# Taking the first two weight panels of an eight-core decoder layer in one interleaved pass

## The chip, the cores and the metric

The kernel runs on the 8 cores of one Trainium2 chip. Each core computes 256 of the 2,048 positions of the sequence with all the weights, and no core talks to another. The time is the device time of the slowest core, in microseconds (us).

## The reference

One layer of a decoder, in float32. The residual stream x (2048 x 1024) goes through one input projection; its columns are the inputs of three groups, and the groups' outputs go through one output projection:

```python
(c_a, c_glu, c_gate, g_u, g_v, g_gate, xq, x_gate) = split(x @ w_in + b_in)
y_conv = silu(layernorm(causal_conv31(c_a * sigmoid(c_glu))))      # 768 channels
y_gmlp = gelu(g_u) * (causal 128x128 mixing of layernorm(gelu(g_v)) + bs)
y_xatt = softmax(q @ k.T / sqrt(128)) @ v                          # k, v = mem @ w_kv + b_kv, 256 memory rows
y = concat(y_conv * silu(c_gate), y_gmlp * silu(g_gate), y_xatt * silu(x_gate)) @ w_out + b_out
x = layernorm(2 ** 0.25 * x + y)
```

Every product is made in three matmuls, since each operand is split in a high part (a cast to float32r) and a low part (what the cast left out): high x high, high x low and low x high.

## The kernel before, in words

The weights are cut into 34 panels of 1 MB (128 partitions x 8 blocks of 128 rows x 256 columns): 26 of the input projections in the order glu0, a0, glu1, a1, glu2, a2, k0, k1, q0, q1, ..., then 8 of the output projection. A panel goes through four steps. SP loads it into one of three stages (`w_stage`, `load_w`, the DMA issue on L313). ACT casts it to its high half (`weight_hi`, L554). GpSimd (POOL) and VectorE (DVE) each write a part of its low half (`weight_lo`, L718 and L781), cut by `piece`: POOL has 3/8 of panels 0 to 4 and 7/8 of panels 5 to 25. Then TensorE (PE) multiplies it (`project`): a panel of the first six takes 48 matmuls of 288 positions (two chunks of 24), a later one 48 of 256. SP loads panel j when both low halves of panel j - 3 are written, ACT casts it when panel j - 3 is multiplied.

The first panels come in pieces, so that the work can start with a part of a panel: `PIECES` gives how many of the 8 row blocks each piece has, and x comes in the same pieces as panel 0. A chunk of a panel below 6 has a bank of its own out of banks 4, 5 and 6, in turn, and waits until the chunk three before it is read.

Panels k0, k1 and the two of `mem_v` have the memory as their other operand: SP loads it whole (1 MB, L333), ACT casts it in two halves (L672), POOL subtracts one half (L735) and DVE the other (L936). PE asks for both (`mem_split`) ahead of panel 6. The rows of biases (1 MB when spread over 128 partitions, L336) are first read in `mix_bias` (L944), at panel 10.

Each engine works its instructions off in the order in which they are written, and that order is by hand. DVE, beside the low halves, does the convolution: 186 taps (L847, L849, L853), which `tap_plan` spreads over panels 2 to 23.

## Time and profile before

| | |
|---|---|
| median of 2 runs | 246.56 us (246.55 to 246.57) |
| the profiled execution's own time | 247.22 us, of which its slowest core, core 4, spans 245.5 us |
| spans of the 8 cores | 238.9 to 245.5 us |
| PE busy | 219.4 us (89%), 1584 matmuls |
| DVE busy | 203.1 us (83%), 355 instructions |
| POOL busy | 153.4 us (62%), 64 instructions |
| ACT busy | 113.2 us (46%), 142 instructions |
| DMA | 43.38 MB, mean 177 GB/s, queue q1 52.9% of 16 engines |
| longest lines of the chain | PE banks L362 33%, DMA w_stage<-in_weights 17%, DVE banks L853 9% |

Times of a row are microseconds from the start of that core's span. Busy time of PE does not say that PE works at its peak, and an engine's busy time may hold a wait that the profile does not show as one.

### The profile page before, as it was taken

The page shows a single profiled execution, that of the slowest core. Times are in us where ns is not written, and L with a number is a line of the kernel's source. Part 1 is how long each engine was busy: PE and PEld are TensorE (multiplying, and loading weights), DVE is VectorE, ACT ScalarE, POOL GpSimd, SP SyncE. Part 2 cuts the span into 40 slices and gives each one's busy share as a digit, 9 for nine tenths or more (in the row PEclk, how much of TensorE's full clock was granted, in tenths as well). Part 3 has the DMA queues.
Part 4 walks back from the last instruction along what each step waited for, and adds up shares of the span by engine and source line. Part 5 has one row for each costly group of instructions (what it writes and reads, how often), then busy time and mean ns, then how long its engine had stood idle before and what let it go on. Part 6 is the DMA issues. An engine that isn't in the chain of part 4 may idle for free.

```text
span 245.5 us, 3980 instructions; the slowest of 8 cores (238.9 to 245.5 us)
## 1 busy us (share of the span) xinstructions
PE 219.4 (89%) x1584; PEld 208.2 (85%) x1584; DVE 203.1 (83%) x355; ACT 113.2 (46%) x142; POOL 153.4 (62%) x64
## 2 busy tenths in 40 slices
PE   7399899889999979999999977999999969946990
PEld 7399899879999979999999977999998857735880
DVE  2362669199999999999999999999999379896485
ACT  4445653273646448877515546643451066630010
POOL 2253789099898656697662884799866174790031
PEclk9779999999999999999999999999999997995998
DMA  6999599947554534444405342398409957200022
GB/s 98 311 217 323 176 276 304 322 152 291 208 175 171 194 151 174 171 172 174 171 0 191 153 171 99 120 336 304 175 23 240 288 220 255 89 0 0 0 85 85
DMA packets 8642, 43.38 MB, mean 177 GB/s; under 512 B 944, under 2 KB 2096, under 8 KB 4272
## 3 DMA queue, kind: packets, MB, share of 16 engines
q1 hardware_dynamic: 8624, 43.13, 52.9%
q8 instruction: 12, 0.20, 0.3%
q14 instruction: 6, 0.05, 0.1%
HBM read 42.08 MB, written 1.05 MB: 176 GB/s over the span
## 4 chain that ended last, share of the span: by engine, by line
PE 40%; DVE 21%; DMA 20%; POOL 7%; ACT 5%; issue 4%; SPq 1%; DVEq 0%; ACTq 0%
PE banks L362 33%; DMA w_stage<-in_weights 17%; DVE banks L853 9%; POOL w_split L718 7%; DVE w_split L781 4%; ACT w_split L554 4%; DMA x_stage<-in_x 3%; PE banks L497 2%; PE banks L498 2%; PE banks L499 2%; PE banks L455 1%; DVE x_lo L791 1%; DVE conv_in L1001 1%; DVE mix_bias L944 1%; DVE k_split L816 1%
## 5 line engine op out<-in xcount | busy, mean ns | idle before, releaser
L718 POOL TENSOR_TENSOR w_split<-w_stage,w_split 128x1792 fp32r<-128x1792 f32 (+5 forms) x43 | 133.2, 3108 | 64.4 <-ACT w_split L554 64.3
L362 PE MATMUL banks<-x_hi,w_split 128*128 128x256 f32 (+1 forms) x512 | 94.6, 283 | 4.5 <-POOL w_split L718 1.6
L362 PEld LDWEIGHTS banks<-x_hi,w_split 128*128 128x128 f32 x512 | 79.7, 188 | 5.1 <-POOL w_split L718 1.8
L554 ACT CAST w_split<-w_stage 128x2048 fp32r<-128x2048 f32 (+3 forms) x43 | 66.5, 1550 | 33.2 <-DMA w_stage<-in_weights 27.9
L362 PE MATMUL banks<-x_lo,w_split 128*128 128x256 f32 (+1 forms) x256 | 72.3, 282 | 0.0
L853 DVE SCALAR_TENSOR_TENSOR banks<-conv_in,columns,banks 128x256 f32<-128x256 f32 x168 | 68.6, 477 | 0.0
L781 DVE TENSOR_TENSOR w_split<-w_stage,w_split 128x256 fp32r<-128x256 f32 (+5 forms) x43 | 46.5, 1088 | 24.7 <-ACT w_split L554 24.7
L362 PEld LDWEIGHTS banks<-x_lo,w_split 128*128 128x128 f32 x256 | 48.1, 188 | 0.0
L497 PE MATMUL banks<-w_split,y_split 128*128 128x512 f32 (+1 forms) x70 | 28.2, 403 | 7.3 <-issue 5.4
L498 PE MATMUL banks<-w_split,y_split 128*128 128x512 f32 (+1 forms) x70 | 27.4, 391 | 0.0
L499 PE MATMUL banks<-w_split,y_split 128*128 128x512 f32 (+1 forms) x70 | 27.3, 390 | 0.0
L388 PE MATMUL banks<-x_hi,w_split 128*128 128x288 f32 x96 | 22.2, 320 | 4.6 <-POOL w_split L718 4.6
L497 PEld LDWEIGHTS banks<-w_split,y_split 128*128 128x128 f32 x70 | 14.0, 199 | 10.9 <-issue 5.8
L388 PEld LDWEIGHTS banks<-x_hi,w_split 128*128 128x128 f32 x96 | 17.4, 209 | 5.5 <-issue 3.0
L362 PE MATMUL banks<-w_split,x_hi 128*128 128x256 f32 x96 | 16.7, 278 | 0.0
L499 PEld LDWEIGHTS banks<-w_split,y_split 128*128 128x128 f32 x70 | 14.0, 200 | 2.8
L498 PEld LDWEIGHTS banks<-w_split,y_split 128*128 128x128 f32 x70 | 14.2, 202 | 2.5
L723 POOL TENSOR_TENSOR rstd<-var_eps,neg_half 128x2 f32<-128x2 f32 (+1 forms) x4 | 3.5, 874 | 19.6 <-DVE var_eps L1048 15.9
L388 PE MATMUL banks<-x_lo,w_split 128*128 128x288 f32 x48 | 15.2, 317 | 0.0
L362 PEld LDWEIGHTS banks<-w_split,x_hi 128*128 128x128 f32 x96 | 14.5, 188 | 0.0
L913 DVE TENSOR_TENSOR y_split<-y_t,y_split 128x512 fp32r<-128x512 f32 x8 | 13.4, 1680 | 0.1
L362 PE MATMUL banks<-w_split,x_lo 128*128 128x256 f32 x48 | 13.3, 277 | 0.0
(103 smaller groups left out, 254.3 us busy)
## 6 DMA issues: line engine op xcount, KB each, us to landing
w_stage<-in_weights SPq DMA_DIRECT2D x31, 1024.0 KB, 5.4
w_stage<-in_weights SPq DMA_DIRECT2D x6, 256.0 KB, 6.8
out_rows<-in_out_rows SPq DMA_DIRECT2D x1, 1536.0 KB, 9.8
w_stage<-in_weights SPq DMA_DIRECT2D x2, 512.0 KB, 12.1
mem_stage<-in_mem SPq DMA_DIRECT2D x1, 1024.0 KB, 11.5
y_t<-in_bias_rows SPq DMA_DIRECT2D x1, 1024.0 KB, 14.7
residual<-in_x_rows SPq DMA_DIRECT2D x1, 1024.0 KB, 9.3
out_y<-residual SPq DMA_DIRECT2D x4, 256.0 KB, 2.0
```

The lines of the kernel that those rows point to most:

```text
L362: m = pe.matmul(dst, w, v, start=(n == 0), stop=(n == len(terms) - 1))
L388: m = pe.matmul(bank_of(j, c), panel[:, a, k, c * P:(c + 1) * P], xs[b][:, k, :], start=(k == 0 and (a, b) == (0, 0)), stop=(k == KD - 1 a ...
L455: m = pe.transpose(dst[:, c, mc * OWN + t * P:mc * OWN + (t + 1) * P], probs[:, i, c * T + t, mc * P:(mc + 1) * P], ident[:])
L497: pe.matmul(d, yh, wh, start=(n == first_n and c == 0), stop=False)
L498: pe.matmul(d, yh, wl, start=False, stop=False)
L499: m = pe.matmul(d, yl, wh, start=False, stop=(n == last_n and c == 1))
L554: act.copy(whl[:, j % WR, 0, e], wstage[:, j % WR, e]).then_inc(w_hi, 1)
L718: pool.tensor_tensor(whl[:, j % WR, 1, e], wstage[:, j % WR, e], whl[:, j % WR, 0, e].bitcast(F32), ALU.subtract).then_inc(w_lo_pool, 1)
L723: pool.tensor_tensor(rstd[:, n:n + width], ve[:, n:n + width], neg_half[:, 0:width], ALU.pow).then_inc(ln_rstd, 1)
L781: dve.tensor_tensor(whl[:, j % WR, 1, e], wstage[:, j % WR, e], whl[:, j % WR, 0, e].bitcast(F32), ALU.subtract).then_inc(w_lo_dve, 1)
L853: dve.scalar_tensor_tensor(even_sum[:] if k == TAPS - 1 else acc[k % 2], src, w, acc[k % 2], ALU.mult, ALU.add).then_inc(tap_done, 1)
L913: dve.tensor_tensor(y_part(1, n), y_pair(n), y_part(0, n).bitcast(F32), ALU.subtract).then_inc(y_split, 1)
```

## The change

The first two panels (glu0 and a0) are stored together, row block by row block: block 0 of panel 0, block 0 of panel 1, block 1 of panel 0 and so on. They come in six pieces, four of one row block and two of two, beside the same pieces of x, into stages 0 and 1 seen as one. ACT casts each piece at once for both panels, DVE alone writes their low halves, and PE multiplies each piece by both panels, into the four banks 4, 5, 6 and 3. Panel 2 now comes in four pieces and panel 3 in two. The memory comes in two halves with a panel after each, and the rows of biases in three parts behind panels 7, 8 and 9. ACT casts the memory's halves one panel later than before (the second two panels later), and POOL and DVE subtract at panel 4, not 3. (The packing of the weights on the host, and a dozen lines that only name a part's own semaphore, are left out below.) The banks of later panels are counted anew; each panel from 6 on still waits for the one three before it.

```diff
@@ -101,10 +102,13 @@
     WR = 3
-    PIECES = {0: (1, 1, 2, 2, 1, 1), 1: (2, 2, 2, 2), 2: (4, 4)}
+    PIECES = {0: (1, 1, 1, 1, 2, 2), 2: (2, 2, 2, 2), 3: (4, 4)}
     XQ = len(PIECES[0])
-    pieces_of = lambda j: len(PIECES[j]) if j in PIECES else 1
+    pieces_of = lambda j: len(PIECES[j]) if j in PIECES else int(j != 1)
     pieces_to = lambda j: sum(pieces_of(i) for i in range(j + 1))
+    pool_pieces_to = lambda j: pieces_to(j) - pieces_to(0)
     k_piece = lambda j, n: slice(sum(PIECES[j][:n]), sum(PIECES[j][:n + 1]))
...
@@ -190,6 +194,7 @@
         bs_bc, bv_bc, bmv_bc = bias_bc[:, 0:DC], bias_bc[:, DC:2 * DC], bias_bc[:, 2 * DC:2 * DC + DX]
+        BIAS_PARTS = (slice(0, DC), slice(2 * DC, 2 * DC + DX), slice(DC, 2 * DC))
         b_in_col = lambda c: cols[:, c:c + 1]
...
@@ -216,12 +221,17 @@
         def bank_of(j, c=0):
+            n = 2 * j + c
+            if n < 4:
+                return PS[:, (4, 5, 6, 3)[n], 0:XW]
             if j < 6:
-                return PS[:, 4 + (2 * j + c) % 3, 0:XW]
-            return PS[:, 4 + (j - 6) % 3, :].rearrange("p (c s) -> p c s", c=2)
-        out_bank = lambda t, half: PS[:, ((6, 4), (5, 7))[t][half], :]
+                return PS[:, 4 + (n - 4) % 3, 0:XW]
+            return PS[:, 4 + (j - 4) % 3, :].rearrange("p (c s) -> p c s", c=2)
+        out_bank = lambda t, half: PS[:, ((5, 6), (4, 7))[t][half], :]
+        stage_two = wstage[:, 0:2, :].rearrange("p j (x e) -> p (j x e)", x=KD).rearrange("p (k j e) -> p j k e", k=KD, j=2)
+        split_two = lambda part, k: whl[:, 0:2, part, :].rearrange("p j (k e) -> p j k e", k=KD)[:, :, k, :]
         quarter_bank = lambda q: out_bank(0, q)[:, 0:QUARTER]
...
@@ -230,11 +240,12 @@
         x_landed = [sem(f"x{n}_landed") for n in range(XQ)]
-        mem_landed, rows_landed = sem("memory_landed"), sem("residual_landed")
+        mem_landed, rows_landed = [sem(f"memory{n}_landed") for n in range(2)], sem("residual_landed")
         w_landed = [sem(f"w_landed{s}") for s in range(WR)]
...
         cols_landed, ws_landed = sem("columns_landed"), sem("ws_landed")
-        bias_landed, out_rows_landed = sem("bias_rows_landed"), sem("out_rows_landed")
+        bias_landed = [sem(f"{what}_bias_rows_landed") for what in ("mix", "memory_v", "v")]
+        out_rows_landed = sem("out_rows_landed")
         stored = sem("out_stored")
...
@@ -294,6 +305,9 @@
             return (sig_ready if kind == "glu" else h_raw), 2 * p + n % 2 + 1
+        def chunk_before(n):
+            return n - 4 if n < 7 else n - 3
         def pair_released(u):
...
@@ -310,31 +324,41 @@
                 e = piece(j, n)
-                sp.dma_start(wstage[:, j % WR, e], weights[j][:, e]).then_inc(landed(j, n)[0], 16)
+                sp.dma_start(wstage[:, j % WR, e], weights[j - 2][:, e]).then_inc(landed(j, n)[0], 16)
             def load_w(j):
                 if j >= WR:
-                    sp.wait_ge(w_lo_pool, pieces_to(j - WR))
                     sp.wait_ge(w_lo_dve, pieces_to(j - WR))
+                    sp.wait_ge(w_lo_pool, pool_pieces_to(j - WR))
                 for n in range(pieces_of(j)):
...
                 sp.dma_start(x_stage[:, k, :], x[:, k, :]).then_inc(x_landed[n], 16)
-                load_piece(0, n)
-            for n in range(pieces_of(1)):
-                load_piece(1, n)
+                at = slice(k.start * 2 * PC, k.stop * 2 * PC)
+                sp.dma_start(wstage[:, 0:2, :].rearrange("p j e -> p (j e)")[:, at],
+                             first_two[:, at]).then_inc(landed(0, n)[0], 16)
+            for n in range(pieces_of(2)):
+                load_piece(2, n)
                 if n == 1:
                     sp.dma_start(cols[:], columns).then_inc(cols_landed, 16)
-            for j in range(2, 6):
+            for j in (3, 4):
                 load_w(j)
-            sp.dma_start(mem_stage[:], mem).then_inc(mem_landed, 16)
+            sp.dma_start(mem_stage[:, 0:KH, :], mem[:, 0:KH, :]).then_inc(mem_landed[0], 16)
+            load_w(5)
+            sp.dma_start(mem_stage[:, KH:KD, :], mem[:, KH:KD, :]).then_inc(mem_landed[1], 16)
+            load_w(6)
             sp.dma_start(ws_nat[:], ws).then_inc(ws_landed, 16)
-            sp.dma_start(bias_bc, bias_rows.rearrange("o e -> (o e)").partition_broadcast(P)).then_inc(bias_landed, 16)
-            for j in range(6, IN):
+            load_w(7)
+            for j in range(8, 8 + len(BIAS_PARTS)):
+                e = BIAS_PARTS[j - 8]
+                sp.dma_start(bias_bc[:, e], bias_rows[:, e].rearrange("o e -> (o e)").partition_broadcast(P)).then_inc(
+                    bias_landed[j - 8], 16)
+                load_w(j)
+            for j in range(8 + len(BIAS_PARTS), IN):
                 load_w(j)
...
@@ -366,6 +390,20 @@
                 return [(w(a, k), v(b, k)) for k in range(steps) for a, b in ((0, 0), (0, 1), (1, 0))]
+            def first_two_panels():
+                for n in range(XQ):
+                    pe.wait_ge(x_split, n + 1)
+                    pe.wait_ge(w_lo_dve, n + 1)
+                    for j in range(2):
+                        panel = whl[:, j, :, :].rearrange("p h (k e) -> p h k e", k=KD)
+                        for c in range(2):
+                            for k in range(KD)[k_piece(0, n)]:
+                                for a, b in ((0, 0), (0, 1), (1, 0)):
+                                    m = pe.matmul(bank_of(j, c), panel[:, a, k, c * P:(c + 1) * P], (x_hi, x_lo)[b][:, k, :],
+                                                  start=(k == 0 and (a, b) == (0, 0)), stop=(k == KD - 1 and a == 1))
+                            if n == XQ - 1:
+                                m.then_inc(half_done if c == 0 else panel_done, 1)
             def project(j):
...
@@ -373,16 +411,12 @@
                     for n in range(pieces_of(j)):
-                        if j == 0:
-                            pe.wait_ge(x_split, n + 1)
-                        pe.wait_ge(w_lo_pool, pieces_to(j - 1) + n + 1)
+                        pe.wait_ge(w_lo_pool, pool_pieces_to(j - 1) + n + 1)
                         pe.wait_ge(w_lo_dve, pieces_to(j - 1) + n + 1)
                         for c in range(2):
-                            if n == 0 and 2 * j + c >= 3:
-                                pe.wait_ge(*chunk_released(2 * j + c - 3))
+                            if n == 0:
+                                pe.wait_ge(*chunk_released(chunk_before(2 * j + c)))
                             for k in range(KD)[k_piece(j, n)]:
...
@@ -399,17 +433,13 @@
                     for c in range(2):
-                        n = 2 * j + c
-                        if n >= 3:
-                            pe.wait_ge(*chunk_released(n - 3))
+                        pe.wait_ge(*chunk_released(chunk_before(2 * j + c)))
                         m = product(bank_of(j, c), three(lambda a, k: panel[:, a, k, c * P:(c + 1) * P],
...
                     return
-                for b in {6: (3, 4), 7: (4, 5), 8: (5,)}.get(j, (j - 3,)):
-                    pe.wait_ge(*bank_released(b))
+                pe.wait_ge(*bank_released({6: 4, 7: 5, 8: 5}.get(j, j - 3)))
                 for c in range(2):
...
@@ -548,6 +579,11 @@
         def _(act):
+            def hi_of_two(n):
+                k = k_piece(0, n)
+                act.wait_ge(*landed(0, n))
+                act.copy(split_two(0, k), stage_two[:, :, k, :]).then_inc(w_hi, 1)
             def hi_piece(j, n):
...
@@ -648,28 +684,21 @@
                 x_hi_piece(n)
-                hi_piece(0, n)
-            for n in range(pieces_of(1)):
-                hi_piece(1, n)
-                if n == 1:
-                    act.wait_ge(cols_landed, 16)
-                    evacuate(0)
+                hi_of_two(n)
+            weight_hi(2)
+            act.wait_ge(cols_landed, 16)
             for j in range(IN):
...
                 else:
-                    if j == 0:
-                        weight_hi(2)
-                    else:
-                        evacuate(j)
+                    evacuate(j)
                     weight_hi(j + WR)
-                if j == 2:
-                    act.wait_ge(mem_landed, 16)
-                    for k in (slice(0, KH), slice(KH, KD)):
-                        act.copy(mem_parts[:, 0, k, :], mem_stage[:, k, :]).then_inc(mem_hi, 1)
+                if j in (3, 4):
+                    k = slice((j - 3) * KH, (j - 2) * KH)
+                    act.wait_ge(mem_landed[j - 3], 16)
+                    act.copy(mem_parts[:, 0, k, :], mem_stage[:, k, :]).then_inc(mem_hi, 1)
                 elif j == 6:
...
@@ -727,10 +756,9 @@
                                pattern=[[-1, P]], channel_multiplier=1).then_inc(idr, 1)
-            for j in range(WR):
-                weight_lo(j)
+            weight_lo(2)
             for j in range(IN):
-                if j == 3:
+                if j == 4:
                     pool.wait_ge(mem_hi, 1)
...
@@ -775,6 +803,12 @@
         def _(dve):
+            def lo_of_two(n):
+                k = k_piece(0, n)
+                dve.wait_ge(w_hi, n + 1)
+                dve.tensor_tensor(split_two(1, k), stage_two[:, :, k, :], split_two(0, k).bitcast(F32),
+                                  ALU.subtract).then_inc(w_lo_dve, 1)
             def lo_piece(j, n):
...
@@ -921,9 +955,8 @@
                 x_lo_piece(n)
-                lo_piece(0, n)
-            for j in range(1, WR):
-                weight_lo(j)
+                lo_of_two(n)
+            weight_lo(2)
             dve.wait_ge(cols_landed, 16)
...
@@ -931,7 +964,7 @@
                     tap(g, k)
-                if j == 3:
+                if j == 4:
                     dve.wait_ge(mem_hi, 2)
...
@@ -977,10 +1010,7 @@
                     y_lo(2)
-                if j == 1:
-                    weight_lo(WR)
-                if j > 0:
-                    weight_lo(j + WR)
+                weight_lo(j + WR)
                 for g, k in taps[len(taps) // 2:]:
```

On SP, the issues from panel 1's third piece (before), or panel 2's first (now), up to the first loads behind panel 6; `in_mem` is the memory, `in_ws` the mixing weights of the gMLP group, `in_bias_rows` the biases. Before:

```order
L330 DMA columns<-in_columns 128x269
L313 DMA w_stage<-in_weights 128x512 x2
L313 DMA w_stage<-in_weights 128x1024 x2
L313 DMA w_stage<-in_weights 128x2048 [waits w_lo_by_vector,w_lo_by_gpsimd] x3
L333 DMA mem_stage<-in_mem 128x2048
L334 DMA ws_rows<-in_ws 128x768
L336 DMA y_t<-in_bias_rows 128x2048
L313 DMA w_stage<-in_weights 128x2048 [waits w_lo_by_vector,w_lo_by_gpsimd] x20
```

Now:

```order
L327 DMA w_stage<-in_weights 128x512 x2
L327 DMA w_stage<-in_weights 128x1024 [waits w_lo_by_gpsimd,w_lo_by_vector]
L327 DMA w_stage<-in_weights 128x1024
L327 DMA w_stage<-in_weights 128x2048 [waits w_lo_by_gpsimd,w_lo_by_vector]
L350 DMA mem_stage<-in_mem 128x1024
L327 DMA w_stage<-in_weights 128x2048 [waits w_lo_by_gpsimd,w_lo_by_vector]
L352 DMA mem_stage<-in_mem 128x1024
L327 DMA w_stage<-in_weights 128x2048 [waits w_lo_by_gpsimd,w_lo_by_vector]
L354 DMA ws_rows<-in_ws 128x768
L327 DMA w_stage<-in_weights 128x2048 [waits w_lo_by_gpsimd,w_lo_by_vector]
```

What stood in one block of three loads ahead of panel 6 now stands with a panel load between each two, and no biases come ahead of panel 7.

On ACT, around the cast of the memory (`mem_split`), from the evacuation of glu1 on; `sigmoid_or_v` is the evacuation of a glu panel. Before:

```order
L554 CAST w_split<-w_stage 128x2048 [waits w_landed1,panel_done]
L580 ACTIVATE sigmoid_or_v<-banks,columns 128x288 [waits first_chunk_done]
L580 ACTIVATE sigmoid_or_v<-banks,columns 128x288 [waits panel_done]
L554 CAST w_split<-w_stage 128x2048 [waits w_landed2,panel_done]
L672 CAST mem_split<-mem_stage 128x1024 [waits memory_landed]
L672 CAST mem_split<-mem_stage 128x1024
L554 CAST w_split<-w_stage 128x2048 [waits w_landed0,panel_done]
L580 ACTIVATE sigmoid_or_v<-banks,columns 128x288 [waits conv_in_unmasked,first_chunk_done]
```

Now:

```order
L616 ACTIVATE sigmoid_or_v<-banks,columns 128x288 [waits first_chunk_done]
L616 ACTIVATE sigmoid_or_v<-banks,columns 128x288 [waits panel_done]
L590 CAST w_split<-w_stage 128x2048 [waits w_landed2,panel_done]
L590 CAST w_split<-w_stage 128x2048 [waits w_landed0,panel_done]
L701 CAST mem_split<-mem_stage 128x1024 [waits memory0_landed]
L616 ACTIVATE sigmoid_or_v<-banks,columns 128x288 [waits conv_in_unmasked,first_chunk_done]
L616 ACTIVATE sigmoid_or_v<-banks,columns 128x288 [waits panel_done]
L590 CAST w_split<-w_stage 128x2048 [waits w_landed1,panel_done]
```

The two halves of the memory's cast stood together ahead of the cast of panel 6. Now the first stands behind the cast of panel 6, and the second behind the evacuation of panel 4 and the cast of panel 7.

On DVE, around the memory's low half, `banks<-conv_in` are taps of the convolution. Before:

```order
L936 TENSOR_TENSOR mem_split<-mem_stage,mem_split 128x1024 [waits mem_hi_ready]
L781 TENSOR_TENSOR w_split<-w_stage,w_split 128x256 [waits w_hi_ready]
L853 SCALAR_TENSOR_TENSOR banks<-conv_in,columns,banks 128x256 [waits tap_done] x9
L781 TENSOR_TENSOR w_split<-w_stage,w_split 128x256 [waits w_hi_ready]
L853 SCALAR_TENSOR_TENSOR banks<-conv_in,columns,banks 128x256 [waits tap_done] x5
```

Now:

```order
L887 SCALAR_TENSOR_TENSOR banks<-conv_in,columns,banks 128x256 [waits tap_done] x4
L815 TENSOR_TENSOR w_split<-w_stage,w_split 128x256 [waits w_hi_ready]
L887 SCALAR_TENSOR_TENSOR banks<-conv_in,columns,banks 128x256 [waits tap_done] x9
L969 TENSOR_TENSOR mem_split<-mem_stage,mem_split 128x1024 [waits mem_hi_ready]
L815 TENSOR_TENSOR w_split<-w_stage,w_split 128x256 [waits w_hi_ready]
```

Nine taps and a panel's low half now stand ahead of the memory's low half, which is directly behind them and ahead of the low half of panel 7.

## Rows read from the trace of the kernel before

**Rows 1.** Cores view: span and mean granted TensorE clock of three cores.
```profile
core 4: 245.5 us, clock 0.963
...
core 6: 239.5 us, clock 0.970
core 7: 244.4 us, clock 0.956
```

**Rows 2.** Windows, core 4: stretch, length, PE, PEld, DVE, ACT, POOL busy, clock, DMA share, GB/s.
```profile
0.00:4.00 4.00, 2.75 (x13) 2.75 (x14) 0.53 (x2) 1.92 (x3) 0.74 (x7) 1.00 0.48 84
4.00:8.00 4.00, 2.40 (x13) 1.99 (x12) 0.98 (x3) 0.92 (x3) 0.52 (x1) 1.00 0.89 179
8.00:12.00 4.00, 1.90 (x7) 1.62 (x7) 1.88 (x4) 2.71 (x5) 1.48 (x2) 0.59 0.99 339
12.00:16.00 4.00, 4.00 (x19) 4.00 (x20) 4.00 (x8) 2.58 (x7) 3.18 (x5) 0.56 1.01 280
16.00:20.00 4.00, 4.00 (x33) 4.00 (x32) 0.73 (x2) 1.76 (x4) 0.34 (x2) 1.00 1.00 206
```

**Rows 3.** Timeline, PE, core 4: start, length, work, count, idle before and releaser.
```profile
9.03 0.58 PE L388 MATMUL banks<-x_hi,w_split 128*128 128x288 f32 x1 [2.63 <-POOL w_split L718]
...
11.88 0.58 PE L388 MATMUL banks<-x_hi,w_split 128*128 128x288 f32 x1 [1.07 <-POOL w_split L718]
...
25.77 0.40 PE L388 MATMUL banks<-x_hi,w_split 128*128 128x288 f32 x1 [0.89 <-POOL w_split L718]
...
49.66 0.40 PE L362 MATMUL banks<-x_hi,w_split 128*128 128x288 f32 x1 [1.42 <-ACT sigmoid_or_v L580]
...
53.64 0.62 PE L362 MATMUL banks<-mem_split,w_split 128*128 128x256 f32 x3 [0.54 <-POOL w_split L718]
```

**Rows 4.** Timeline, ACT, core 4: an early cast, then memory, panel 6 and glu2.
```profile
9.46 0.67 ACT L601 CAST x_hi<-x_stage 128x576 fp32r<-128x576 f32 x1 [1.14 <-DMA x_stage<-in_x]
...
39.22 2.00 ACT L672 CAST mem_split<-mem_stage 128x1024 fp32r<-128x1024 f32 x2 [3.30 <-DMA mem_stage<-in_mem]
47.31 1.90 ACT L554 CAST w_split<-w_stage 128x2048 fp32r<-128x2048 f32 x1 [6.09 <-DMA w_stage<-in_weights]
49.11 0.89 ACT L580 ACTIVATE sigmoid_or_v<-banks,columns 128x288 f32<-128x288 f32 x2
```

**Rows 5.** Timeline, SP, core 4: the last load issued ahead of panel 6's.
```profile
28.62 1.06 SPq L336 DMA_DIRECT2D y_t<-in_bias_rows  x1
```

**Rows 6.** Timeline, POOL, core 4: low halves of the memory and of three panels.
```profile
40.35 2.42 POOL L735 TENSOR_TENSOR mem_split<-mem_stage,mem_split 128x1024 fp32r<-128x1024 f32 x1
49.29 12.55 POOL L718 TENSOR_TENSOR w_split<-w_stage,w_split 128x1792 fp32r<-128x1792 f32 x3 [6.52 <-ACT w_split L554]
```

**Rows 7.** Timeline, DVE, core 4: low halves of panels and of the memory.
```profile
10.84 0.48 DVE L781 TENSOR_TENSOR w_split<-w_stage,w_split 128x320 fp32r<-128x320 f32 x1
...
28.60 1.49 DVE L781 TENSOR_TENSOR w_split<-w_stage,w_split 128x1280 fp32r<-128x1280 f32 x1 [1.06 <-ACT w_split L554]
...
41.85 2.00 DVE L936 TENSOR_TENSOR mem_split<-mem_stage,mem_split 128x1024 fp32r<-128x1024 f32 x1
...
59.35 2.77 DVE L781 TENSOR_TENSOR w_split<-w_stage,w_split 128x256 fp32r<-128x256 f32 x1
```

**Rows 8.** Timeline, PE: panel 6 and the wait for mix_bias; cores 6, 7, 4.
```profile
49.72 6.52 PE L362 MATMUL banks<-mem_split,w_split 128*128 128x256 f32 x54
87.18 1.65 PE L362 MATMUL banks<-k_split,q_probs_v_split 128*128 128x256 f32 x12 [1.37 <-DVE mix_bias L944]
...
52.43 3.79 PE L362 MATMUL banks<-mem_split,w_split 128*128 128x256 f32 x31 [0.56 <-POOL w_split L718]
...
90.80 1.42 PE L362 MATMUL banks<-k_split,q_probs_v_split 128*128 128x256 f32 x10 [1.38 <-DVE mix_bias L944]
```

**Rows 9.** Timeline, PE: the last wait of the output projection, cores 6 and 4.
```profile
216.46 0.76 PE L497 MATMUL banks<-w_split,y_split 128*128 128x512 f32 x1 [5.34 <-issue]
...
222.94 0.77 PE L497 MATMUL banks<-w_split,y_split 128*128 128x512 f32 x1 [5.35 <-issue]
```

26 lines of the change are left out of this document (16 added, 10 removed).

## The prediction

> **What bounds the kernel now.** I read the cores view first. The slowest core is core 4 with 245.5 us; core 7 spans 244.4 and core 6 only 239.5 [rows 1]. So a change must be priced on the late cores. The sum is made against the profiled execution's own 247.22 us (the span and 1.7 us around it), which is 0.66 above the median of 246.56; the difference that comes out is taken off the median.
>
> The timeline of PE on core 4 shows that PE is the bound nearly throughout: after 11.88 us it idles only where a row names a wait [rows 3]. At the start it works six matmuls, waits 2.63 us, works six, waits 1.07, and then runs through the first two panels, which have 96 matmuls, until 24.88; it waits 0.89 for panel 2. The windows show the price of these waits: the granted clock is 0.59 in 8 to 12 us and 0.56 in 12 to 16, so some 6.8 us at its lower level, 1.2 GHz, after a stretch of mostly idle PE [rows 2]. Next come 1.42 us in the middle of panel 5 and 0.54 ahead of panel 6 [rows 3]. Their cause stands on ACT: it waited 6.09 us for the weights of panel 6, cast them at 47.31, and only then evacuated glu2, which PE needed [rows 4]. These weights queued behind the memory, the mixing weights and the biases, the last of them issued at 28.62 [rows 5].
>
> Does time won at panel 6 last? Core 6 starts panel 6 3.92 us ahead of core 4 (49.72 and 53.64) and comes out of the wait for mix_bias 3.62 ahead (87.18 and 90.80), both after an equal wait of 1.37 or 1.38 [rows 3, 8]. So yes: behind panel 6 the engines keep their distances and the shift passes through. A further 2.86 us between these cores arise at the end, since the last wait of the output projection is over 6.48 apart [rows 9]; the change does not touch that.
>
> **Terms of the change.** A matmul of 288 positions at full clock: 25.77 to 48.24 are three and a half panels, 168 matmuls, so 0.134 us each and 6.42 a panel [rows 3].
>
> *First two panels.* A piece of one row block is now 147 KB of x and 262 KB of weights. By the windows, core 4 had moved 0.34 MB after 4 us, 1.05 after 8, 2.41 after 12 and 3.53 after 16 [rows 2]. A landing lags behind that: x of the third piece, with which 0.85 MB were asked for, was cast at 9.46, when by the sums the core had moved 1.5 [rows 2, 4]. The new second block completes 0.82 MB, so it lands at about 9.3. The cast is taken as 0.6 us (0.67 for 576 columns [rows 4]); DVE's low half of 512 is between 0.48 for 320 and 1.49 for 1280, by interpolation 0.68 [rows 7]; with a hop between engines PE starts block 1 at 10.8. Block 0, twelve matmuls of 1.6 us, is done by then. From 10.8 PE should not starve: the 12 matmuls of a block take 1.6 us or more, and at 339 GB/s [rows 2] a block needs 1.2. The last piece: 3.28 MB are moved at 15.1, land by 16.6, are cast and subtracted in 1.0 and 1.2, and leave 24 matmuls, 3.2 us: 22.0, hidden behind PE. That DVE does all low halves there (1,536 more columns, 1.6 us) is hidden too: it was busy 7.4 of the first 16 us [rows 2].
>
> Before, 84 matmuls took from 11.88 to 24.88, 13.0 us, of which 11.3 are their full-clock time and 1.7 the low clock's. Now 84 remain at 10.8. If the low clock ends where it did (15.5 us by the windows' shares), it covers 4.7 us and not 3.6, and costs 1.7 x 4.7 / 3.6, or 2.2. The two panels are then done at 24.3; if the stretch is half as long, at 23.4. I take 24.1. Panel 2 landed behind them long ago and the 0.89 goes: panel 2 starts at **24.1, not 25.77: 1.7 us won.**
>
> *The late weights of panel 6.* The biases and the mixing weights, 1.44 MB, are no longer ahead of them; at the 280 GB/s of 12 to 16 us [rows 2] that is 5.1 us of the 6.09 that ACT waited. The last 1.0 comes from the order: half of the memory is now asked for ahead of panel 5, whose load waits for a stage, and so fills a pause of the queue. What ACT may still wait, PE would not notice, as its own request comes 8 us behind that of ACT. So 1.42 and 0.54 go: with the term above **3.6 us**, and PE would ask for panel 6 at 24.1 + 4 x 6.42 = 49.8.
>
> *The memory's second half.* This is what is late next. Panel 4 ends at T = 24.1 + 3 x 6.42 = 43.4. ACT then evacuates one chunk of glu2 (0.45, [rows 4]), casts panel 7 (1.9), then the second half (1.0): T + 3.4. But the low half of panel 7 reached POOL one cast earlier, at T + 2.4, and takes 4.2 us (12.55 for three, [rows 6]), until T + 6.6. DVE's subtraction of the memory does not run beside that: before, it began at 41.85 while POOL's ran from 40.35 to 42.77, and took 2.00, to 43.85, 1.08 behind POOL's end; and a 256-column one began at 59.35 and took 2.77, to 62.12, 0.28 behind POOL's end at 61.84 [rows 6, 7]. So the second half is ready at T + 6.6 + 1.1 = T + 7.7 = 51.1, and PE, which asked at 49.8, waits 1.4. If panel 6's own cast is a microsecond late, POOL is too: then 51.8. I take 51.2 against 53.64: **2.4 us won**. Bounds: 0 if POOL's instruction comes behind DVE's, 2.1 if both delays add.
>
> Behind that wait on DVE stand the low half of panel 7 and the taps, on ACT nothing; the low half of panel 7 took DVE its turn behind panel 6's start before too, and the nine taps that moved ahead of the wait are done while DVE has nothing else, so the taps come no later to PE.
>
> *Free edits.* The biases, 1.05 MB, now come with panels 8 to 10. A panel and its third of them need 5.0 us at 280 GB/s, and PE takes 5.7 for a panel of 256 columns (6.42 x 256 / 288): hidden, by stages that are loaded ahead; if that cover went, a wait of 1.2 us, a third's time. The other numbering of banks keeps every distance of three panels.
>
> The other late core: core 7 starts panel 6 at 52.43 [rows 8]; if it also starts at 51.2, it spans 243.2. So core 4 at 243.1 has company, and little more can be won on the slowest core. **Sum: 247.22 - 2.3 = 244.9 in the profiled execution, 244.3 as the median.**
>
> The Trainium skill (DMA: Bandwidth & Descriptors, Bandwidth) speaks against the cut transfers: batch to 1 MiB or more, with 341 GB/s at 1 MB and 138 at 64 KB. The trace does not bear it out in the stretch with the smallest pieces, which moved 339 GB/s; by the rule the start would be some 3 us slower, and its outcome is the third rival below.
>
> **The rivals.** *No block on DVE*: POOL gets its instruction later than DVE, or the second half is cast early. Then PE starts panel 6 at 49.8, 3.9 us won: 242.7. For it: nothing but chance in the order of two engines 1 us apart; against it both rows above. *The end of the late cores heals*: the 2.86 us that core 4 loses late come from transfers, which may fall otherwise when all cores arrive together: 244.3 - 2.8 = 241.5. For it: core 6 lacks them. Against: the same bytes are asked for at the same place. *The pieces come slower* (slower than before): the windows fall to 206 GB/s in 16 to 20 us [rows 2]; if that rate holds from 8 us on, the remaining 2.2 MB take 10.8 us, land at 20.3, and the two panels end at 25.7 with the casts and the last 24 matmuls; the memory's half (panel 6's cast late as well) then ends at 25.7 + 19.3 + 8.4 = 53.4, or, with PE idle longer and the low clock lasting 3.4 us more (1.6), 55.0: up to 1.4 us lost, 247.9. It decides where the last piece lands later than 20 us. *The first block's wait vanishes* (x and weights early, clock never low): 22.0, and panel 6 at 49.1 even with the block: 4.5 won, 242.0.
>
> **How the numbers follow.** The forecast 244.3 has a chance of 0.50 (243.3 to 245.3 by its bounds), no block 0.15, the healed end 0.12, slow pieces 0.15, the early start 0.08. The range takes in all but the far ends: 241.2 to 247.2. Two per cent is 4.9 us, about what a measurement can tell from no change: faster than 241.6 needs two of the gains together or the healed end at its best, 0.13; slower than 251.5 needs a transfer fault that no row shows, 0.03; within, 0.84.
>
> **What would show it.** In the new profile: PE's wait behind its first block near 2 us and ending near 10.8; panel 2 starting near 24.1 without a wait; the cast of panel 6 no longer behind a DMA; ahead of panel 6 a wait of 1.4 us for the memory's low half, whose DVE instruction is about 4 us long for 1.1 of work; the mix_bias wait unchanged at 1.38. Wrong it would be if the low clock lasts longer, or if the slowest core is one whose end got worse.

## The result: slower, 257.85 us against 246.56

The changed kernel takes 257.85 us (median of 11 executions, 252.81 to 269.82) and the kernel before 246.56 (median of 10, 245.54 to 247.83). The ratio of the comparable executions is 1.0314, with a 95% interval of 1.026 to 1.0369: slower, where 244.3 was forecast with a range of 241.2 to 247.2. That ratio takes only the four shortest executions of the changed kernel; the eight in which every core had a granted clock of 0.94 or more took 252.81 to 259.12, with a median of 256.45, 4% above. In some executions of any kernel here the cores of a die show a granted clock of 0.80 to 0.91 and come out some per cent later; the times, spans and counts of cores below leave out what is under 0.94, unless they say otherwise.

The profiled execution took 254.54 us. The cores view, as in [rows 1]:

```profile
core 1: 252.1 us, clock 0.964
core 2: 241.3 us, clock 0.968
core 3: 252.8 us, clock 0.957
core 4: 250.8 us, clock 0.957
...
core 7: 250.4 us, clock 0.970
```

The loss is not spread evenly. Core 2 is at 241.3, as fast as a core of before; four cores are over 250, where none was over 245.5. Over all executions 46 of 86 cores spanned over 247.5 us, and of the kernel before 0 of 318 in the later comparisons.

**The start went better than forecast.** The windows of core 4, columns as in [rows 2]:

```profile
8.00:12.00 4.00, 4.00 (x22) 3.94 (x21) 2.30 (x4) 2.60 (x5) 0.00 (x0) 1.00 1.01 266
12.00:16.00 4.00, 3.14 (x24) 2.90 (x22) 2.61 (x4) 2.42 (x4) 0.00 (x0) 1.00 1.00 371
```

PE is busy for the whole of 8 to 12 us, where it was busy for 1.9 before. The column of the clock says 1.00, but the matmuls say otherwise. Until 10.84 us one follows the other by 0.24 us, as before in the stretch with a clock of 0.50; only then by 0.13:

```profile
6.54 0.58 PE L402 MATMUL banks<-x_hi,w_split 128*128 128x288 f32 x1 [1.08 <-DVE w_split L809]
...
9.88 0.45 PE L402 MATMUL banks<-x_lo,w_split 128*128 128x288 f32 x1
...
11.92 0.29 PE L402 MATMUL banks<-x_lo,w_split 128*128 128x288 f32 x1
...
16.21 0.37 PE L402 MATMUL banks<-x_hi,w_split 128*128 128x288 f32 x1 [1.07 <-DVE w_split L809]
```

So the low clock was there, from 6.54 to 10.84, for 18 matmuls. What went is the wait for the second block: none on this core. The two windows moved 2.55 MB together, and the same two moved 2.48 before [rows 2]. The rows of PE on core 4 that answer to [rows 3, 8]:

```profile
22.64 0.29 PE L422 MATMUL banks<-x_hi,w_split 128*128 128x288 f32 x1
...
30.84 0.37 PE L422 MATMUL banks<-x_hi,w_split 128*128 128x288 f32 x1 [1.69 <-DVE conv_in L834]
...
50.57 5.70 PE L386 MATMUL banks<-mem_split,w_split 128*128 128x256 f32 x48 [0.46 <-DVE mem_split L969]
57.47 2.75 PE L386 MATMUL banks<-mem_split,w_split 128*128 128x256 f32 x22 [1.20 <-DVE conv_in L834]
63.64 0.35 PE L386 MATMUL banks<-x_hi,w_split 128*128 128x256 f32 x1 [0.47 <-POOL w_split L747]
70.36 0.35 PE L386 MATMUL banks<-x_hi,w_split 128*128 128x256 f32 x1 [0.88 <-POOL w_split L747]
98.05 2.93 PE L386 MATMUL banks<-k_split,q_probs_v_split 128*128 128x256 f32 x12 [8.32 <-DVE mix_bias L977]
```

Panel 2 starts at 22.64 and not at 25.77, and panel 6 at 50.57 and not at 53.64: 3.1 us won. Then it turns. From panel 6 to the other side of mix_bias this core takes 47.5 us, and took 37.2 before [rows 3, 8]. Of these 10.3 us, 9.5 are named by the rows: 1.20, 0.47, 0.88, and 8.32 where 1.38 stood. The core passes mix_bias 7.25 us late. Behind the wait the granted clock is 0.50 until 103 us, and by 152.85 the core is 9.96 us late. The rest comes back near the end, where the wait of 1.97 us at 201.89 and the low clock behind it are absent: 250.8 against 245.5.

**Two kinds of core.** Cores 1, 3 and 4 wait 8.3 us for mix_bias. The other five wait 1.4 or 1.5 there, but 3.3 to 4.3 us ahead of panel 6. Core 7, in the timeline of PE and, from 52 us, the windows:

```profile
55.84 4.39 PE L386 MATMUL banks<-mem_split,w_split 128*128 128x256 f32 x19 [4.31 <-DVE mem_split L969]
...
95.85 1.68 PE L386 MATMUL banks<-k_split,q_probs_v_split 128*128 128x256 f32 x12 [1.46 <-DVE mix_bias L977]
```

```profile
52.00:56.00 4.00, 0.16 (x1) 0.19 (x2) 4.00 (x2) 1.46 (x1) 4.00 (x2) 0.80 0.97 196
56.00:60.00 4.00, 4.00 (x19) 4.00 (x20) 4.00 (x2) 0.00 (x0) 4.00 (x2) 0.50 0.16 43
```

It asked at 51.53, but starts panel 6 3.4 us later than before. And the wait costs a second time: the granted clock is 0.50, that is 1.2 GHz, in the next 4 us, with 19 matmuls in them. From there to mix_bias passed are 40.0 us where [rows 8] and the core's row of before (89.59) give 37.2; on the other four it took 38.6 to 40.0.

### The profile page after: what moved, and what is told of

It is laid out like the page before. It is cut to its first block, busy times and chain, and to the rows that moved or that the text cites. A ratio compares the mean times of both kernels' runs of the same rounds, so it can differ in the third digit from the quotient of the medians.

```text
span 252.8 us, 3970 instructions; the slowest of 8 cores (241.3 to 252.8 us)
## 1 busy us (share of the span) xinstructions
PE 219.8 (87%) x1584; PEld 209.0 (83%) x1584; DVE 215.9 (85%) x354; ACT 113.2 (45%) x141; POOL 146.8 (58%) x57
## 4 chain that ended last, share of the span: by engine, by line
PE 45%; DVE 28%; DMA 7%; POOL 6%; ACT 6%; issue 4%; SPq 2%; DVEq 0%; ACTq 0%
PE banks L386 35%; DVE w_split L815 9%; DVE banks L887 8%; POOL w_split L747 6%; DMA w_stage<-in_first_two 4%; ACT w_split L590 3%; DMA w_stage<-in_weights 3%; PE banks L422 3%; PE banks L527 2%; PE banks L528 2%; PE banks L529 2%; DVE y_split L947 2%; SPq L339 1%; ACT gate_tmp L679 1%; DVE mem_split L969 1%
## 5 line engine op out<-in xcount | busy, mean ns | idle before, releaser
L747 POOL TENSOR_TENSOR w_split<-w_stage,w_split 128x1792 fp32r<-128x1792 f32 (+4 forms) x36 | 126.6, 3525 | 78.6 <-ACT w_split L590 78.5
L386 PE MATMUL banks<-x_hi,w_split 128*128 128x256 f32 (+1 forms) x480 | 88.2, 282 | 4.5 <-POOL w_split L747 3.0
L590 ACT CAST w_split<-w_stage 128x2048 fp32r<-128x2048 f32 (+2 forms) x36 | 61.8, 1718 | 32.2 <-DMA w_stage<-in_weights 20.1
L386 PE MATMUL banks<-x_lo,w_split 128*128 128x256 f32 (+1 forms) x240 | 67.6, 282 | 0.0
L815 DVE TENSOR_TENSOR w_split<-w_stage,w_split 128x256 fp32r<-128x256 f32 (+4 forms) x36 | 49.6, 1388 | 10.8 <-ACT w_split L590 10.8
L386 PEld LDWEIGHTS banks<-x_lo,w_split 128*128 128x128 f32 x240 | 45.1, 188 | 0.0
L527 PE MATMUL banks<-w_split,y_split 128*128 128x512 f32 (+1 forms) x70 | 27.1, 387 | 5.2 <-issue 5.2
L528 PE MATMUL banks<-w_split,y_split 128*128 128x512 f32 (+1 forms) x70 | 26.7, 381 | 0.0
L529 PE MATMUL banks<-w_split,y_split 128*128 128x512 f32 (+1 forms) x70 | 26.6, 380 | 0.0
L527 PEld LDWEIGHTS banks<-w_split,y_split 128*128 128x128 f32 x70 | 13.6, 195 | 8.0 <-issue 5.6
L402 PE MATMUL banks<-x_hi,w_split 128*128 128x288 f32 x64 | 13.9, 300 | 4.2 <-DVE w_split L809 4.2
L947 DVE TENSOR_TENSOR y_split<-y_t,y_split 128x512 fp32r<-128x512 f32 x8 | 16.7, 2095 | 0.0
L422 PE MATMUL banks<-x_hi,w_split 128*128 128x288 f32 x64 | 14.5, 318 | 2.3 <-DVE conv_in L834 2.3
L529 PEld LDWEIGHTS banks<-w_split,y_split 128*128 128x128 f32 x70 | 13.6, 194 | 2.6
L528 PEld LDWEIGHTS banks<-w_split,y_split 128*128 128x128 f32 x70 | 13.6, 194 | 2.4
```

What stands on the lines that cost most here:

```text
L386: m = pe.matmul(dst, w, v, start=(n == 0), stop=(n == len(terms) - 1))
L402: m = pe.matmul(bank_of(j, c), panel[:, a, k, c * P:(c + 1) * P], (x_hi, x_lo)[b][:, k, :], start=(k == 0 and (a, b) == (0, 0)), stop=(k = ...
L422: m = pe.matmul(bank_of(j, c), panel[:, a, k, c * P:(c + 1) * P], xs[b][:, k, :], start=(k == 0 and (a, b) == (0, 0)), stop=(k == KD - 1 a ...
L527: pe.matmul(d, yh, wh, start=(n == first_n and c == 0), stop=False)
L528: pe.matmul(d, yh, wl, start=False, stop=False)
L529: m = pe.matmul(d, yl, wh, start=False, stop=(n == last_n and c == 1))
```

## The mechanism, read from two cores

DVE and POOL on core 4, in the timeline (start, length; idle and releaser in brackets). DVE's 256-column low half is L815, POOL's is L747; POOL's select of L769 masks the mixing weights. The first POOL row holds the low halves of panels 7 and 8, and panel 7's took 5.06 us.

```profile
49.09 1.23 DVE L969 TENSOR_TENSOR mem_split<-mem_stage,mem_split 128x1024 fp32r<-128x1024 f32 x1 [2.66 <-ACT mem_split L701]
49.17 9.24 POOL L747 TENSOR_TENSOR w_split<-w_stage,w_split 128x1792 fp32r<-128x1792 f32 x2
50.23 4.28 DVE L815 TENSOR_TENSOR w_split<-w_stage,w_split 128x256 fp32r<-128x256 f32 x1
58.35 0.88 POOL L769 TENSOR_SCALAR_AFFINE_SELECT ws_lower<-ws_rows 128x768 f32<-128x768 f32 x1
59.19 4.07 POOL L747 TENSOR_TENSOR w_split<-w_stage,w_split 128x1792 fp32r<-128x1792 f32 x1
59.95 3.60 DVE L815 TENSOR_TENSOR w_split<-w_stage,w_split 128x256 fp32r<-128x256 f32 x1
67.96 2.30 DVE L815 TENSOR_TENSOR w_split<-w_stage,w_split 128x256 fp32r<-128x256 f32 x1
74.88 1.70 DVE L815 TENSOR_TENSOR w_split<-w_stage,w_split 128x256 fp32r<-128x256 f32 x1
81.21 2.53 DVE L815 TENSOR_TENSOR w_split<-w_stage,w_split 128x256 fp32r<-128x256 f32 x1
...
92.47 3.96 POOL L747 TENSOR_TENSOR w_split<-w_stage,w_split 128x1792 fp32r<-128x1792 f32 x1 [3.08 <-ACT w_split L590]
94.36 2.09 DVE L909 TENSOR_SCALAR neg_max<-score_max 128x4 f32<-128x4 f32 x1
```

The same on core 2, where panel 7's took 4.02:

```profile
46.78 8.98 POOL L747 TENSOR_TENSOR w_split<-w_stage,w_split 128x1792 fp32r<-128x1792 f32 x2
47.99 3.89 DVE L969 TENSOR_TENSOR mem_split<-mem_stage,mem_split 128x1024 fp32r<-128x1024 f32 x1
51.81 4.23 DVE L815 TENSOR_TENSOR w_split<-w_stage,w_split 128x256 fp32r<-128x256 f32 x1
60.62 0.42 DVE L815 TENSOR_TENSOR w_split<-w_stage,w_split 128x256 fp32r<-128x256 f32 x1
62.09 4.08 POOL L747 TENSOR_TENSOR w_split<-w_stage,w_split 128x1792 fp32r<-128x1792 f32 x1 [5.32 <-ACT w_split L590]
```

The work of L815 takes 0.42 us (60.62). Where it begins while POOL's subtraction runs, it is done about 0.3 us behind the end of that: 59.95 + 3.60 is 63.55, POOL's end is 63.26. Even a TENSOR_SCALAR of four numbers a partition takes 2.09 us so (94.36), and is through at 96.45, POOL at 96.43. DVE counts as busy meanwhile. By the Trainium skill (SBUF — State Buffer, Who interferes with whom) a DVE instruction with two inputs in SBUF and a GpSimd instruction that reads SBUF exclude each other for a whole instruction, and the one that issues first wins. By that rule the trace agrees, on both sides: where DVE's subtraction of the memory is first by 0.08 us (core 4, 49.09), it is POOL's low half of panel 7 that takes 5.06 us and not 4.02.

The two cores differ in two races. The first is over the memory. On cores 1, 3 and 4 DVE's subtraction of it begins ahead of POOL's low half of panel 7 and is done in 1.2 to 2.1 us. On the other five it begins behind POOL's, takes 3.9 to 5.0, and PE waits for it.

The second race is over panel 8. On core 2, as on all five, POOL then idles (5.32 us in the row of 62.09), since ACT's next cast waits for the delayed PE. DVE begins panel 8's low half at 60.62, 1.5 us ahead of POOL's for panel 9, and loses nothing. Core 4's begins it at 59.95, 0.76 *behind* POOL's, and is held 3.60. From then on it stays a panel behind: the five 256-column subtractions up to mix_bias lose 9.0 us on core 4, the five of core 2 lose 1.9. So the cores that won the first race lost the second here, and those that lost the first were brought back in step by their own wait.

A third wait is new: near 30 us five cores wait 0.8 to 2.3. Core 3 has the longest, in the timelines of ACT, DVE and PE and the windows:

```profile
27.26 1.05 ACT L590 CAST w_split<-w_stage 128x1024 fp32r<-128x1024 f32 x1 [4.75 <-DMA w_stage<-in_weights]
28.41 3.21 DVE L815 TENSOR_TENSOR w_split<-w_stage,w_split 128x640 fp32r<-128x640 f32 x2 [6.32 <-ACT w_split L590]
31.54 0.93 DVE L834 SCALAR_TENSOR_TENSOR conv_in<-banks,columns,sigmoid_or_v 128x288 f32<-128x288 f32 x2
32.20 0.37 PE L422 MATMUL banks<-x_hi,w_split 128*128 128x288 f32 x1 [2.29 <-DVE conv_in L834]
```

```profile
32.00:36.00 4.00, 3.81 (x18) 3.84 (x19) 3.80 (x8) 1.69 (x3) 3.02 (x1) 0.62 0.97 262
```

PE needs a bank whose evacuation stands in DVE's queue behind panel 3's low half, and that waits for its weights. Since PE is three microseconds earlier now, the weights are late. The clock falls here too, to 0.62.

## Experiments

The theories are named in each text on record; a letter is used anew where its theory had changed.

**1. The two parts alone.** `start_only` has the interleaved start, the four banks and the new pieces; memory, mixing weights and biases are loaded, cast and subtracted as before. `parts_only` is the kernel before with the rest of the change:

```diff
+            sp.dma_start(mem_stage[:, 0:KH, :], mem[:, 0:KH, :]).then_inc(mem_landed[0], 16)
+            load_w(5)
+            sp.dma_start(mem_stage[:, KH:KD, :], mem[:, KH:KD, :]).then_inc(mem_landed[1], 16)
+            load_w(6)
...
-                if j == 2:
-                    act.wait_ge(mem_landed, 16)
+                if j in (3, 4):
...
-                if j == 3:
+                if j == 4:
                     dve.wait_ge(mem_hi, 2)
```

> The interleaved start alone: memory, mixing weights and biases are loaded in one block ahead of panel 6 and the memory is split where the kernel before does it. Theory T (turns): the loss comes from the memory's low half and the low halves behind it on DVE, which wait out POOL's instructions once they are out of step; then this kernel has DVE's 256-column low halves as before (about 4.4 us above 0.42 each in sum, up to mix_bias), the mix_bias wait is 1.38 us on every core, and the time is 244 to 247 us. Theory S (start): DVE doing all low halves of two panels and the evacuation of a0 standing behind panel 3's low half cost the time; then 250 us or more. Theory L (loads): cutting the loads made weights late; then 246 to 247, since here nothing behind panel 3 is cut.

Measured: 247.2 us, one execution; 22 of 22 cores spanned 245.6 or less; all eight profiled cores wait 1.4 or 1.5 for mix_bias. At 45.6 to 48.9 us PE waits 0.3 to 2.1 for ACT on seven cores, since panel 6's weights are late as before. So the start does not cost the 10 us; whether it gains a little, one execution cannot tell.

> The kernel before with only the second part of the change: memory and biases loaded in parts, the memory's halves cast at panels 3 and 4 and subtracted at panel 4. T: the memory's low half on DVE meets POOL's low half of panel 7, PE waits 1 to 4 us for it ahead of panel 6, some cores fall out of step with a mix_bias wait of several us: 249 to 256 us. S: 246.6 or less, as the start is the old one. L: 250 or more, with ACT waiting for the DMA of panels 6 to 10.

Measured: 254.46 and 257.5 us; 12 of 27 cores over 247.5; cores 2 to 5 wait 8.3. All of the loss is in this half of the change.

**2. The memory's lateness.** `mem_early` is the changed kernel with the casts of the memory moved to panel 2 and the subtractions to panel 3. `cast_first` leaves them, but ACT casts the second half ahead of panel 7's weights.

> The changed kernel with its loads as they are, but the memory cast at panel 2 and subtracted by POOL and DVE at panel 3, as in the kernel before. T: the PE wait of 4 us ahead of panel 6 goes, the mix_bias wait is 1.38 us on every core, 242 to 246 us. S and L: as the changed kernel, 252 us or more.

Measured: 251.18, 255.1 and 258.57. No core waits for the memory ahead of panel 6 any more, but 4 of 8 wait 8.3 us for mix_bias, and 15 of 30 cores are over 247.5: theory T, which expected 1.38 on every core, missed in this. The lateness of the memory is a cost of its own, not the cause of the other.

> The changed kernel with one step on ACT moved: the second half of the memory is cast ahead of panel 7's weights, not behind them, so that DVE's subtraction can start before POOL's low half of panel 7. T: DVE's memory instruction takes 1.2 us instead of 3.9, PE's wait ahead of panel 6 falls from 4 us to under 1, and the time to 243 to 248 us. S and L: no change from the changed kernel, 252 us or more.

Measured: 251.88 to 262.81, four executions. All profiled cores wait 1.3 to 1.5 for mix_bias, but DVE's subtraction still takes 3.9 us on six cores, behind POOL's of panel 7, and PE waits 3.1 to 3.7. Theory T missed again. The cast was not what made it late: on these six it is done 3.8 to 4.4 us before DVE comes to the subtraction, and there DVE is held.

**3. No low halves on DVE.** POOL writes all 2048 columns of the low halves of panels 6 to 25:

```diff
-        cut = at + (... 7 * width // 8 if j < IN else 6 * width // 8)
+        cut = at + (... 7 * width // 8 if j < 6 else width if j < IN else 6 * width // 8)
...
+                if 6 <= j < IN:
+                    return
```

> The changed kernel, but POOL writes the whole low half of panels 6 to 25 (2048 columns, by 4.07 us for 1792 some 4.65), and DVE none of it (20 instructions less). Theory T (out of step): the 8.3 us wait at mix_bias on some cores comes from DVE's 256-column low halves each waiting out a POOL instruction; without them no core shows it, the mix_bias wait is 1.4 us or less everywhere, and the time falls by 5 us or more, to 244 to 249 us (the memory's low half still waits 4 us). Rival U (DVE is simply late, because the memory's low half and its taps come later): taking 20 short instructions of 0.42 us away wins at most 2.1 us up to mix_bias, so 6 us of wait stay there and the time is 250 us or more.

Measured: 245.19, 246.5, 247.0 and 249.01 us; none of 32 cores over 247.5. The wait for mix_bias is gone. POOL takes 4.63 for a panel where it took 4.07, and a wait of 2.8 us for the split of v appears near 150 us. The wait for the memory ahead of panel 6 has gone too, but for 0.58 us on core 3: on all eight cores DVE comes to it ahead of POOL's panel 7. On core 4, POOL's row and one of DVE's beside it:

```profile
57.14 3.62 DVE L890 SCALAR_TENSOR_TENSOR banks<-conv_in,columns,banks 128x256 f32<-128x256 f32 x9
57.94 4.63 POOL L748 TENSOR_TENSOR w_split<-w_stage,w_split 128x2048 fp32r<-128x2048 f32 x1
```

Nine taps take 0.40 each under a running POOL: with one input in SBUF and one in a bank they are not held. So it is the meeting of DVE's and POOL's subtractions that costs some 10 us. The same edit on the other two kernels:

> The kernel before with the same edit: POOL alone writes the low halves of panels 6 to 25. T: its cores are in step, so only the 4.4 us lost up to mix_bias go from DVE; the 1.38 us wait at mix_bias goes, the waits of PE for POOL behind panel 6 grow by 0.6 each: 244 to 247 us. U: 246 to 248 us.

Measured: 246.74, and 246.08 with one core just under 0.94. Nothing to tell apart from the kernel before: the 1.4 for mix_bias are gone and a wait of 2.8 near 149 us stands where two of 1.6 and 1.5 did.

> The changed kernel with the memory split where the kernel before does it, and POOL alone writing the low halves of panels 6 to 25. T: neither the 4 us wait for the memory nor the 8.3 us wait at mix_bias is there on any core; with the time won at the start and at panel 6, 240 to 245 us. U: as the kernel with the memory early alone, 250 us.

Measured: 244.69, 245.97, 246.49 and 247.09; no core over 245.2. The long waits are gone, but the 240 to 245 of theory T was too hopeful: PE waits 1.3 to 2.7 us near 32 on four cores, for DVE's evacuation.

**4. Late weights as a synchroniser?** In the kernel before, panel 6's weights came late [rows 4], POOL was idle 6.52 us ahead of them [rows 6], and ACT, POOL and DVE began that panel together. My next theory was that the change had lost this. First the changed kernel with its loads in the old order:

```diff
             sp.dma_start(mem_stage[:, KH:KD, :], mem[:, KH:KD, :]).then_inc(mem_landed[1], 16)
-            load_w(6)
             sp.dma_start(ws_nat[:], ws).then_inc(ws_landed, 16)
-            load_w(7)
-            for j in range(8, 8 + len(BIAS_PARTS)):
-                e = BIAS_PARTS[j - 8]
+            for n, e in enumerate(BIAS_PARTS):
                 sp.dma_start(bias_bc[:, e], ...).then_inc(bias_landed[n], 16)
+            for j in range(6, IN):
                 load_w(j)
```

> The changed kernel, with the mixing weights and all three bias parts asked for in a row ahead of panel 6's weights again, as before; the interleaved start, the halves of the memory and their later cast and subtraction stay. Theory T (the late weights of panel 6 make ACT, POOL and DVE start together, and without that the two low halves of each panel fall out of step on some cores): ACT waits 4 us or more for panel 6's weights on every core, DVE's 256-column low halves lose under 7 us up to mix_bias on every core, PE waits 1.3 to 1.5 us for mix_bias, and the time is 245 to 250, by 4 or more under the 254 of the changed kernel. Theory U (the later subtraction of the memory's second half sets the engines out of step, whenever the weights land): two or more cores wait 8.3 us for mix_bias, and the time is 252 to 258.

Measured: 262.94. Refuted. ACT waited 10 us for the weights, and still four of eight cores waited 8.3 us. Core 0, in the timelines of ACT, DVE and POOL (its granted clock was 0.854; cores 2 and 3, at 0.970 and 0.965, show the same):

```profile
46.28 1.90 ACT L586 CAST w_split<-w_stage 128x2048 fp32r<-128x2048 f32 x1 [10.09 <-DMA w_stage<-in_weights]
52.69 3.25 DVE L965 TENSOR_TENSOR mem_split<-mem_stage,mem_split 128x1024 fp32r<-128x1024 f32 x1 [0.51 <-ACT mem_split L697]
64.82 4.06 POOL L743 TENSOR_TENSOR w_split<-w_stage,w_split 128x1792 fp32r<-128x1792 f32 x1
65.57 3.59 DVE L811 TENSOR_TENSOR w_split<-w_stage,w_split 128x256 fp32r<-128x256 f32 x1
```

They did begin panel 6 together, but the memory comes behind it, and the race is lost by 0.75 us.

The other way round, the kernel before with the bias rows in parts (the mixing weights behind panel 6's) and nothing else:

> The kernel before, with one thing of the change: the mixing weights come behind panel 6's and the bias rows in three parts with panels 8 to 10. The memory is loaded in one block, cast and subtracted where it was before. Theory T: ACT's wait for panel 6's weights falls from 6.1 us to under 3, the engines are not set going together any more, and on two or more cores DVE's low halves lose 12 us or more up to mix_bias and PE waits about 8.3 there: 250 to 256. Theory U: the place of the memory's subtraction is as before, so every core stays in step with the wait of 1.38, panel 6 starts up to 2 us earlier and the time is 244.5 to 246.8.

Measured, ten executions: 245.54, 245.64, 245.89 and 246.43 with no core over 247.5, and six from 251.61 to 256.2 with one or two such cores each, 9 of 80 in all. Each theory had one half right. The same program has two outcomes, and which core is late changes from one execution to the next. Its profiled execution holds both: core 5 (the first two rows) and core 7, then PE's wait on each.

```profile
58.38 0.41 DVE L788 TENSOR_TENSOR w_split<-w_stage,w_split 128x256 fp32r<-128x256 f32 x1
58.92 4.06 POOL L725 TENSOR_TENSOR w_split<-w_stage,w_split 128x1792 fp32r<-128x1792 f32 x1 [1.25 <-ACT w_split L561]
...
58.41 4.05 POOL L725 TENSOR_TENSOR w_split<-w_stage,w_split 128x1792 fp32r<-128x1792 f32 x1 [0.51 <-ACT w_split L561]
58.62 4.12 DVE L788 TENSOR_TENSOR w_split<-w_stage,w_split 128x256 fp32r<-128x256 f32 x1
...
87.80 1.65 PE L369 MATMUL banks<-k_split,q_probs_v_split 128*128 128x256 f32 x12 [1.37 <-DVE mix_bias L951]
97.00 1.23 PE L369 MATMUL banks<-k_split,q_probs_v_split 128*128 128x256 f32 x4 [8.32 <-DVE mix_bias L951]
```

Half a microsecond ahead: nothing. A fifth of one behind: 8.3 us. I then read this place on all 72 cores of the nine profiles in which DVE has low halves. On 16 of them DVE's next low half behind POOL's select, that of panel 8, begins while POOL writes panel 9's, and is held (3.56 to 4.25 us). These are the 16 that wait 8.3 us; the other 56 wait 0.4 to 1.6. A long hold alone is not the sign. Where POOL is at the same panel as DVE, holds of 3.6 to 3.9 us (panel 9 on cores 3 and 4 of `cast_first` and core 7 of `parts_only`, panel 10 on core 3 here) leave the wait at 1.4. So do the holds of 4.2 us over panel 7 on the five cores of the changed kernel, where POOL is at panel 8 but idles next.

**5. Forcing the order.** That is a sign, not yet a cause. POOL is made to leave DVE the first place, by a wait that costs nothing where DVE is ahead anyway:

```diff
+                if j == 6:
+                    pool.wait_ge(w_lo_dve, pieces_to(8))
                 weight_lo(j + WR)
```

On the kernel with the bias rows in parts, and once more:

> The kernel with the bias rows in parts alone, and one wait more: POOL begins panel 9's low half only when DVE has done that of panel 8. Without it, 6 of its 10 executions had one or two cores 7 us or more late (251.6 to 256.2) and 4 had none (245.5 to 246.4). Theory V (the race between DVE's low half of panel 8 and POOL's of panel 9 is the cause): no core of any execution is late, the median is 245.3 to 246.6, and no core waits 8.3 us for mix_bias. Theory W (the lost race is only a sign of engines that are late already): DVE is held at the next POOL instruction instead, late cores stay, and the median is 249 or more.

> The kernel with the bias rows in parts and the one forced race, once more. Theory V: no core of an undisturbed execution spans over 247.5 us, where 9 of 80 did without the forced race; 245.3 to 246.6. Theory W: late cores stay, 249 or more.

Measured, both together: none of 28 cores over 247.5; in the two profiles all 16 cores wait 1.4, though only six of these had 0.94 or more. One execution alone counts for the time, at 249.25 and above the expected range with a slowest core of 247.5, so the time is not settled.

On the changed kernel itself:

> The changed kernel itself with the same wait of POOL ahead of panel 9 and nothing else. Theory V: no core waits 8.3 us for mix_bias; the waits of 3.3 to 4.3 us ahead of panel 6 for the memory and of 1 to 2 near 30 us stay, so that the slowest core spans 246 to 250 and the time is 247.5 to 251.5, some 5 under the changed kernel. Theory W: cores with 8.3 us stay, 253 to 258.

Measured: 249.63, one execution, and no core waits 8.3: 0 of 8, where the changed kernel had 3. (Four of these eight were under 0.94, core 4 below at 0.870.) Over all executions 6 of 26 cores are over 247.5, none over 250.5, where 46 of 86 were. Core 4:

```profile
62.10 0.41 DVE L817 TENSOR_TENSOR w_split<-w_stage,w_split 128x256 fp32r<-128x256 f32 x1
62.60 4.07 POOL L747 TENSOR_TENSOR w_split<-w_stage,w_split 128x1792 fp32r<-128x1792 f32 x1 [1.22 <-DVE w_split L817]
```

POOL gave up 1.22 us. PE waits 1.37 for mix_bias and not 8.32: it got back 6.95. The waits ahead of panel 6 stay, 0.7 to 4.6 us, and with them the late cores that are left.

And on the one with the early memory:

> The changed kernel with the memory cast at panel 2 and subtracted at panel 3, and the same wait of POOL ahead of panel 9. Without the wait 12 of 24 cores were late. Theory V: none is late, every core waits 1.3 to 1.6 us for mix_bias, 244.0 to 247.5. Theory W: some cores still wait 8.3 us, 250 to 256.

Measured: 245.29, 246.78, 249.61 and 252.27. Six cores in step, two not: these won the forced race and lost the next one, DVE's panel 9 against POOL's panel 10. Core 5:

```profile
58.29 8.06 POOL L748 TENSOR_TENSOR w_split<-w_stage,w_split 128x1792 fp32r<-128x1792 f32 x2 [1.22 <-DVE w_split L818]
62.62 4.01 DVE L818 TENSOR_TENSOR w_split<-w_stage,w_split 128x256 fp32r<-128x256 f32 x1
95.73 2.50 PE L386 MATMUL banks<-k_split,q_probs_v_split 128*128 128x256 f32 x10 [8.32 <-DVE mix_bias L980]
```

With the four races before mix_bias all forced (`if 6 <= j <= 9`, and `pieces_to(j + 2)`):

> The changed kernel with the memory cast at panel 2 and subtracted at panel 3; POOL begins the low halves of panels 9, 10, 11 and 12 only when DVE has done that of the panel before. Theory V in its wider form (any of these races, once lost, puts DVE a panel behind up to mix_bias): no core waits 8.3 us, where two of eight did with the first race forced alone, and the undisturbed executions are at 244.5 to 246.8. Theory W (DVE is too slow on some cores whatever the order, and POOL now waits for it): the 8.3 us come back as waits of PE for POOL's low halves, 249 or more.

Measured: 247.05 to 249.15, and 1.0067 of before (1.0022 to 1.0112). None of 54 cores is over 247.5 and all eight wait 1.4 or 1.5: the cause holds in its wider form. The times are 0.3 to 2.4 us above the top of what was expected: PE now waits 0.7 to 0.9 for DVE's evacuation near 54 to 59 us on four cores, and 1.0 to 1.8 near 30 on four.

**6. The wait near 30 us, and the best version.** DVE evacuates the second panel's chunks ahead of panel 3's low half:

```diff
-                evacuate(j)
+                if j > 1:
+                    evacuate(j)
...
+                if j == 0:
+                    evacuate(1)
                 weight_lo(j + WR)
```

> The interleaved start alone (memory and biases in one block ahead of panel 6), and DVE evacuates panel a0 ahead of panel 3's low half, not behind it. The PE wait of 0.4 to 1.2 us for conv_in near 29.6 us goes on every core. If the start is what costs time there: 0.5 to 1 us faster than the start alone, 245.5 to 246.5 us; if the late weights of panel 6 set the pace of all cores anyway (they come by DMA), no change from the start alone, 246.5 to 247.5 us.

Measured: in no execution did all cores have 0.94, so there is no time to give. The profile shows the wait gone on all cores, and one of 0.6 to 1.4 for ACT near 31.5 in its place on four.

> The changed kernel with three edits together: the memory is cast at panel 2 and subtracted at panel 3, POOL alone writes the low halves of panels 6 to 25, and DVE evacuates the chunks of the second panel ahead of panel 3's low half. The first two were together before, at a median of 246.2. If the wait of 1 to 2.7 us near 30 us is a real loss on the slowest core, this gives 244.0 to 245.5; if another wait (the sigmoid near 31.5 or 46 us) takes its place, 245.8 to 247.

Measured: 246.03 us (median of 10; 247.05 for before beside it), ratio 0.995 (0.9916 to 0.9984), none of 80 cores over 247.5. This is the best version that was run: half a per cent under the kernel before, which is little over what can be told apart. PE waits 1.7 to 1.9 us near 32 us on three cores, for ACT's sigmoid now: the other wait took the place.

## Why the prediction was wrong, by its steps

- *First two panels*: 24.1 forecast, 22.6 to 23.5 measured on the eight cores. Direction right, size too small, and by other steps than written. The forecast had a wait of 2 us for the second block, which ends at 10.8; core 4 had none there, the other seven 0.25 to 2.2 us. "From 10.8 PE should not starve" failed: on seven cores PE waits 1.0 to 1.6 us near 16 us, for the first piece of two blocks. The low clock came, but early: on core 4 it was over at 10.84, on cores 7 and 2 at 10 and 14.3, and the other five show none. In time this is near the fourth rival (22.0), and not by its reason on core 4. As to small pieces, the prediction's row does not bear on them: the 339 GB/s were moved while pieces of two blocks came too, and the first 8 us, with pieces of one block, had 84 and 179 [rows 2]. Core 4 has 118 and 207 there now, so no run here shows what the size of a piece costs. The "some 3 us" of that paragraph does not follow from the third rival either, which ends the two panels 1.6 us later.
- *The late weights of panel 6* no longer stop PE: right. PE asks for panel 6 at 48.1 to 51.5 on the six cores that wait there, and starts it at 49.7 and 52.9 on cores 1 and 3, against 49.8. What the term left out is the evacuation behind panel 3's low half, 0.8 to 2.3 us on five cores. The sentence "Panel 2 landed behind them long ago" held for panel 2; nothing was said of panel 3.
- *The memory's second half*: the mechanism was right on five cores (DVE waits out POOL's low half of panel 7), and the term was mis-sized. It was 1.4 us, and measured 3.3 to 4.3 on five cores, 0.46 on core 4, and none over 0.25 on cores 1 and 3. DVE's instruction took 3.9 to 5.0 us on the five. On the other three it came first. And the wait was priced once, though the rows of the start [rows 2, 3] showed that the clock falls with a wait: the surcharge was 1.5 to 2.85 us.
- **The step that failed**: "behind panel 6 the engines keep their distances and the shift passes through", with "the taps come no later to PE" and "the mix_bias wait unchanged at 1.38". It was 8.32 on three of eight cores, and this is most of the loss. The step rested on two cores of one execution [rows 3, 8], which were in the same regime. The row that spoke against it was in hand: the low half of 0.4 us that took 2.77 [rows 7]. I used it to price one instruction, and did not ask what happens to the other low halves when DVE's queue moves against POOL's.
- *Free edits*: the bias rows in parts were costed at nothing, hidden by the transfers. Alone they bring 245.5 to 246.4 or 251.6 to 256.2. No run tests the new numbering of the banks by itself.
- *Rivals*: the one on the other side, slower pieces, did not happen. "No block on DVE" did, on cores 1, 3 and 4: core 1 starts panel 6 at 49.7, where the rival had 49.8. It was priced at 3.9 us won, and these are the cores that then wait 8.3. No rival had the outcome.

What stays open: why a core loses the race in one execution and wins it in the next. Where the race is lost, it is by 0.1 to 0.8 us, and landing times of the weights differ by more than that between cores (4.75 and 4.14 us of DMA wait ahead of panel 3 on cores 3 and 4). Nor is it shown why the wait is 8.3 us on every such core, whatever DVE had lost, or why only a low half lost from panel 8 on, with POOL a panel ahead, leads to it.

## What to carry to other kernels

Where two engines exclude each other for whole instructions, a kernel that is in step by luck has a margin, and the trace shows it: the distance between the short instruction's start and the long one's, and which panel each is at. Read it on every core before moving any load, cast or evacuation ahead of it, since a fraction of a microsecond there can be worth eight; then force the order with a wait, or give the short piece to the other engine. Judge such a change on many executions and on each core's span, since the median alone hides that there are two outcomes.

## What I had not expected of the hardware

- A held DVE instruction counts as busy: on core 3 the 21 instructions of L815 with 256 columns have a mean of 1474 ns, where an unhindered one takes 0.42 us. The share of busy time did not show a stall.
- A wait of PE can be paid twice. Behind waits of 4.31, 8.32 and 2.29 us the granted clock was 0.50, 0.50 and 0.62 in the next full window; by mix_bias the wait of 4.31 had cost 2.85 us more, with no other wait over 0.25 us on the way. Behind the wait of 1.69 on core 4 no such loss is seen: panel 6 was asked for at 50.1, and 22.64, four panels of 6.42 and the wait make 50.0. The length of the wait does not decide it alone: at the start a wait of 2.17 us on core 2 was followed by 0.50, one of 2.10 on core 6 by 1.00.
- The column of the clock can say 1.00 where matmuls go at the pace of 0.50, as on core 4 before 10.84 us. The distance between matmuls is the surer reading.
- The same program, on the same chip, has executions of 245.5 and of 256.2 us, all cores at a granted clock of 0.95 or more in both.
